# Attention's mask products on 64 rows, two side by side, in two turns around the values' products

## The chip, the cores and the metric

One Trainium2 chip, all 8 NeuronCores. Each core runs the same program on its own two of the 16 sequences and nothing is exchanged between cores. The metric is the device time of the slowest core, in microseconds (us).

## The reference

A hybrid decoder layer: a token mixer (sparse attention beside a Mamba-2 scan), then an MLP. What matters here is the attention, cut to its core:

```python
score = sum_h w[t,h] * relu(q_idx[t,h] . k_idx[s])          # indexer, 4 heads
idx = top_k(causal(score), 256)                              # 256 keys for each query
logits = q . k[idx] * 64**-0.5 + rel_bias[t5_bucket(t - s)]  # 8 heads, 2 key/value heads
out = softmax(logits) @ v[idx]
```

Sequences have 2048 tokens, the model 1024 channels, heads 64 channels.

## The kernel before

The work goes in pairs of query blocks of 128 tokens: 16 pairs `p`, 8 for each of a core's two sequences. Nothing is gathered. The indexer writes scores `S2`, VectorE finds each query's threshold by a bisection of 26 steps that counts the scores over it (`stage_T`, L1302), and L1323 writes a mask `negm` (queries on the partitions, keys along the row) that is 0 for a chosen key and -30000 for another. Attention (`stage_AT`) is dense over all key tiles `j` up to the query block `i`; the mask is added to the logits on TensorE.

One step of `stage_AT` on TensorE, for a key tile `j` and a query block:

- L673: two products of the keys with the queries, one for each key/value head `g`, each 64 rows deep (rows 0 to 63 and 64 to 127) and 512 columns wide (4 heads x 128 queries), into the banks `ab(0)` and `ab(1)`. They wait for `a_E`, the exponential of the step before, which frees these two banks.
- L676: two products of 128 rows and 512 columns that add the mask: the stationary operand is a 128x128 tile of `negm`, the moving one is the identity four times (`I4`).
- L680: on the two tiles nearest the diagonal, two more that add the relative bias `B8`. The last of these products signals `p_qk`.
- L692: the values' products of the step before (`j - 1`), 128 rows and 512 columns, into `ab(2)` and `ab(3)`.

ScalarE waits for `p_qk` and takes the exponential of both banks in one instruction (L1012). After the last tile it copies the sums and values out of `ab(2)` and `ab(3)` (L1016 to L1021).

The order of the whole program is written out in the list `order`, one for all engines. For pair `p` it first weaves the indexer's products of `p` (`stage_I`, L651 and L653) with the MLP's up products of pair `p - 2` (`stage_U`, L840) and half of the scan of `p - 1` (`stage_X`); then `stage_T` of `p` stands for VectorE, and beside it TensorE has the attention steps of `p - 1` woven with the 16 down products of `p - 2` (`stage_D`, L853), then the rest of the scan, the output projection (L818) and the input projections of `p + 1` (L565 and others):

```python
            order += weave(weave(s_I(p), up), s_X(p - 1, 0, 10)) + cut("T", p, 1)
            both = weave(s_AT(p - 1), dn)
            h = len(both) // 2
            order += weave(both[0:h], s_X(p - 1, 10, 19))
            order += weave(both[h:], cut("AN", pa, 2) + cut("SN", p, 1))
            order += cut("F", p - 2, 1) + s_third(p, p - 1, pa)
```

Pair `q` of a sequence (0 to 7) has 4q + 5 attention steps: 4q + 3 with key products and 2 that have the values' products alone (one behind each query block). Over both sequences 272 steps have key products. `dn` has 16 entries, so for small `q` each attention step has a down product behind it, and for large `q` two attention steps often stand next to each other. Below, "round p" is what `order` has for pair `p`.

Of the kernel before, what the change touches and what calls it, by code (L numbers as in the profile page):

```python
# [141 lines left out]
def build(nseq=2, nt=16):  # L142
# [37 lines left out]
    def take(dt, shape):  # L180
        nfree = int(np.prod(shape[1:]))
        nbytes = (nfree * _DT_SIZE[dt] + 63) // 64 * 64
        off = cur[0]
        cur[0] += nbytes
        assert cur[0] <= AW * 4, f"arena overflow {cur[0]} > {AW * 4}"
        v = arena[:, off // 4:(off + nbytes) // 4]
        if dt != F32:
            v = v.bitcast(dt)
        v = v[:, 0:nfree]
        if len(shape) == 3:  # L190
            v = v.rearrange("p (a b) -> p a b", a=shape[1])
        elif len(shape) == 4:
            v = v.rearrange("p (a b c) -> p a b c", a=shape[1], b=shape[2])
        if shape[0] < 128:
            v = v[0:shape[0]]
        return v
# [12 lines left out]
    ident_bf = take(BF16, [128, 128])  # L209
    negl_bf = take(BF16, [128, 128])  # L210
    I4 = ident_bf.unsqueeze(1).broadcast_to([128, 4, 128])
# [4 lines left out]
    B8 = take(BF16, [128, 2, 8, 128])  # L216
# [49 lines left out]
    qT = [take(BF16, [128, 4, 256]) for _ in range(2)]  # L266
# [9 lines left out]
    negm = take(BF16, [128, 2, L])  # L276
# [51 lines left out]
    def ab(k, n=1):  # L328
        return al[:, k * 512:(k + n) * 512]
# [18 lines left out]
    AU = [0]  # L348
# [11 lines left out]
    def slot(p):  # L360

        return (p % NPS + NPS * (p // NPS)) % (NPS + 1)
# [12 lines left out]
    def sem(name):  # L375
        return es.enter_context(nc.semaphore(name))
# [23 lines left out]
    p_idx, a_relu, v_S, v_max, v_T, v_w, v_cnt, v_uw, v_th, v_thp, v_tf, v_negm = (  # L400
        sem("p_idx"), sem("a_relu"), sem("v_S"), sem("v_max"), sem("v_T"), sem("v_w"), sem("v_cnt"), sem("v_uw"),
        sem("v_th"), sem("v_thp"), sem("v_tf"), sem("v_negm"))
    p_qk, a_E, p_pv, a_lnS, a_rec, a_osb, o_mixA = (
        sem("p_qk"), sem("a_E"), sem("p_pv"), sem("a_lnS"), sem("a_rec"), sem("a_osb"), sem("o_mixA"))
    o_dtin, a_dt, o_a, p_cs, a_cst, a_ex, o_dte, o_negcs, a_dte, o_ddt = (
# [62 lines left out]
    for p in range(NP + 2):  # L468
# [18 lines left out]
        elif p == 1:  # L487
            n = order.index(("T", 1, 0))
            order[at:n] = weave(order[at:n], cut("W", 0, NW + 3)[14:])
            n = order.index(("T", 1, 0))  # L490
# [44 lines left out]
    def tensor(e):  # L535
        pe = Queue(e)
        a_free = [(bar["act"], 0)] * 4
# [119 lines left out]
        def stage_AT(p, k):  # L657
            i0 = 2 * p % nt
            a = 0 if k <= i0 + 1 else 1
            i, j, u = i0 + a, k - a * (i0 + 2), 2 * p + a  # L660

            def tile_at(j):
                return 2 * slot(p - p % NPS + j // 2) + j % 2

            if j <= i:
                n, js = AU[u] + j, tile_at(j)
                pe.wait_ge(a_q, 2 * (p + 1))
                pe.wait_ge(a_k, p + 1)
                pe.wait_ge(v_negm, u + 1)
                for g in range(2):  # L670
                    pe.wait_ge(*a_free[g])
                for g in range(2):
                    e.matmul(out=ab(g), lhsT=kT[g * 64:(g + 1) * 64, js * 128:(js + 1) * 128],  # L673
                             rhs=qT[p % 2][g * 64:(g + 1) * 64, :, a * 128:(a + 1) * 128], start=True, stop=False)
                for g in range(2):
                    mm = e.matmul(out=ab(g), lhsT=negm[:, a, j * 128:(j + 1) * 128], rhs=I4,  # L676
                                  start=False, stop=(i - j > 1))
                if i - j <= 1:
                    for g in range(2):
                        mm = e.matmul(out=ab(g), lhsT=ident_bf, rhs=B8[:, i - j, 4 * g:4 * g + 4, :],  # L680
                                      start=False, stop=True)
                mm.then_inc(p_qk, 1)
                a_free[0] = a_free[1] = (a_E, n + 1)
            if j > 0:
                n = AU[u] + j - 1
                if j == 1:
                    pe.wait_ge(a_v, 3 * (p + 1))
                    for g in range(2):
                        pe.wait_ge(*a_free[2 + g])
                pe.wait_ge(a_E, n + 1)  # L690
                for g in range(2):
                    mm = e.matmul(out=ab(2 + g), lhsT=v1[:, tile_at(j - 1), 64 * g:64 * g + 128], rhs=E_sb[n % 2][:, g, :],  # L692
                                  start=(j == 1), stop=(j == i + 1))
                mm.then_inc(p_pv, 1)
                a_free[2] = a_free[3] = (a_osb, 2 * (u + 1))

        def stage_S(p, k):
            xk = xbcT
# [161 lines left out]
        for st, p, k in order:  # L860
            if st == "A":
                stage_A(p, k)
            elif st == "I":
                stage_I(p, k)
            elif st == "AT":
                stage_AT(p, k)
            elif st == "S":
                stage_S(p, k)
            elif st == "X":
                stage_X(p, k)  # L870
            elif st == "O":
                stage_O(p, k)
            elif st == "O2":
                stage_O2(p, k)
            elif st == "U":
                stage_U(p, k)
            elif st == "D":
                stage_D(p, k)
# [765 lines left out]

    block = es.enter_context(nc.Block())
    block.tensor(tensor)
    block.scalar(scalar)
    block.vector(vector)
# [51 lines left out]
```

## Time and profile before

| | us |
|---|---|
| three runs | 2891.55, 2896.64, 2935.21 (median 2896.64) |
| profiled execution | 2886.81 |
| its span on the slowest core | 2885.3 |
| spans of the 8 cores | 2867.4 to 2885.3 |

The profile is of the slowest core. Busy times are sums over the span; an engine can be busy without setting the end. A row of the timeline merges instructions of one line that follow each other, and gives the start, the time from the first start to the last end, and in brackets how long the engine had been idle and what ended that.

### The profile page before, as it was taken

What the parts mean: (1) busy time and instruction counts of PE and PEld (TensorE: products, weight loads), DVE (VectorE), ACT (ScalarE), POOL (GpSimd) and SP (SyncE); (2) the same over time, 40 slices, a digit from 0 to 9 for tenths busy, and PEclk for the clock granted to TensorE, in tenths of its full rate; (3) what the DMA queues carried; (4) which work ended last, traced back from release to release, by engine and by line L of the source; (5) the groups of instructions that cost most, each with busy time, mean ns of one, the idle gap of its engine ahead of it and who ended that gap; (6) DMA issues with size and microseconds to landing.
All of it is one profiled execution on the core that took longest, in us unless ns stands there. A gap on an engine that the chain in (4) does not pass through costs nothing.

```text
span 2885.3 us, 46660 instructions; the slowest of 8 cores (2867.4 to 2885.3 us)
## 1 busy us (share of the span) xinstructions
PE 2220.3 (77%) x14629; PEld 1362.1 (47%) x14629; DVE 1903.9 (66%) x3147; ACT 1546.7 (54%) x2771; POOL 1150.2 (40%) x916
## 2 busy tenths in 40 slices
PE   1553788978788887878878798989788787882967
PEld 0331546464554635436346465556463634531525
DVE  1128275878889999998005466687989999998000
ACT  3234456565665656555555555566566555543541
POOL 1015344445372513615236363636262433612533
PEclk9875899999898998989989899999999999996989
DMA  9889965555454535436346656565463534421446
GB/s 287 277 272 190 204 217 191 197 187 183 164 169 161 183 117 176 139 127 204 108 140 197 212 176 212 176 212 176 169 196 133 195 120 161 146 95 66 139 153 212
DMA packets 159634, 507.61 MB, mean 176 GB/s; under 512 B 15521, under 2 KB 45217, under 8 KB 156322
## 3 DMA queue, kind: packets, MB, share of 16 engines
q1 hardware_dynamic: 148354, 489.42, 51.9%
q0 software_dynamic: 11040, 15.21, 3.4%
q8 instruction: 124, 2.03, 0.3%
q14 instruction: 116, 0.95, 0.1%
HBM read 480.45 MB, written 42.99 MB: 181 GB/s over the span
## 4 chain that ended last, share of the span: by engine, by line
DVE 34%; PE 32%; ACT 11%; issue 9%; DMA 6%; POOL 4%; SPq 2%; DVEq 1%; ACTq 0%; POOLq 0%
DVE arena L1302 21%; PE be L853 8%; DVE arena L1269 6%; PE be L840 6%; PE be L565 5%; PE be L818 3%; PE al L676 2%; DVE arena L1309 2%; DMA arena<-wblk 2%; DMA arena<-x 2%; DVE arena L1305 2%; PE al L692 2%; DVE arena L1311 1%; PE al L673 1%; SPq L1606 1%
## 5 line engine op out<-in xcount | busy, mean ns | idle before, releaser
L1302 DVE TENSOR_SCALAR_CACHE_REDUCE arena<-arena 128x384 int8<-128x384 f32 (+6 forms) x728 | 1045.6, 1473 | 0.8 <-issue 0.8
L1269 DVE SCALAR_TENSOR_TENSOR arena<-arena 128x512 f32<-128x512 f32 (+3 forms) x320 | 363.6, 1145 | 361.5 <-ACT arena L999 338.2
L840 PE MATMUL be<-arena 128*128 128x256 bf16 x4096 | 497.7, 280 | 14.1 <-ACT arena L1159 6.6
L853 PE MATMUL be<-arena 128*128 128x512 bf16 x2048 | 489.7, 387 | 5.5 <-DMA arena<-wblk 5.0
L1012 ACT ACTIVATE arena<-al 128x1024 bf16<-128x1024 f32 x272 | 278.0, 1022 | 375.8 <-PE al L676 243.4
L1479 POOL TENSOR_TENSOR arena<-arena 128x512 bf16<-128x512 f32 x256 | 309.9, 1217 | 386.8 <-ACT arena L1159 386.2
L840 PEld LDWEIGHTS be<-arena 128*128 128x128 bf16 x4096 | 400.4, 100 | 94.6 <-issue 37.6
L565 PE MATMUL be<-arena 128*128 128x256 bf16 x2048 | 272.7, 300 | 108.7 <-ACT arena L1132 89.7
L853 PEld LDWEIGHTS be<-arena 128*128 128x128 bf16 x2048 | 204.2, 100 | 253.2 <-issue 28.5
L565 PEld LDWEIGHTS be<-arena 128*128 128x128 bf16 x2048 | 218.8, 108 | 164.1 <-issue 117.2
L1159 ACT ACTIVATE arena<-be 128x512 f32<-128x512 f32 x256 | 152.6, 597 | 179.2 <-PE be L840 164.1
L673 PE MATMUL al<-arena 64*128 64x512 bf16 x544 | 109.5, 396 | 149.4 <-ACT arena L1012 116.7
L1462 POOL TENSOR_TENSOR arena<-arena 128x512 bf16<-128x512 f32 x32 | 40.6, 1269 | 407.9 <-ACT arena L1021 407.9
L1309 DVE TENSOR_TENSOR arena<-arena 128x2 f32<-128x2 f32 x364 | 144.4, 397 | 65.1 <-DVE arena L1305 65.1
L999 ACT ACTIVATE arena<-al 128x1024 f32<-128x1024 f32 (+3 forms) x160 | 143.5, 898 | 80.4 <-DVE arena L1269 79.8
L692 PE MATMUL al<-arena 128*128 128x512 bf16 x544 | 169.3, 394 | 3.3 <-ACT arena L1012 3.3
L676 PE MATMUL al<-arena 128*128 128x512 bf16 x544 | 171.2, 397 | 0.0
L673 PEld LDWEIGHTS al<-arena 64*128 64x128 bf16 x544 | 28.8, 93 | 255.4 <-issue 254.5
L1305 DVE SCALAR_TENSOR_TENSOR arena<-arena 128x2 f32<-128x2 f32 x364 | 118.6, 326 | 39.6 <-DVE arena L1302 1.8
L818 PE MATMUL be<-arena 128*128 128x512 bf16 x512 | 128.8, 415 | 6.0 <-ACT arena L1107 5.9
L1311 DVE TENSOR_TENSOR arena<-arena 128x2 f32<-128x2 f32 x364 | 106.3, 292 | 39.8 <-DVE arena L1309 2.4
L1470 POOL TENSOR_TENSOR arena<-arena 128x1024 f32<-128x1024 f32 x32 | 75.1, 2346 | 143.0 <-ACT arena L1132 143.0
(183 smaller groups left out, 3190.1 us busy)
## 6 DMA issues: line engine op xcount, KB each, us to landing
arena<-wblk SPq DMA_DIRECT2D x752, 512.0 KB, 4.6
arena<-x SPq DMA_DIRECT2D x64, 512.0 KB, 4.8
arena<-w_up SPq DMA_DIRECT2D x16, 1024.0 KB, 12.1
out<-arena SPq DMA_DIRECT2D x32, 512.0 KB, 3.0
arena<-w_in SPq DMA_DIRECT2D x8, 1408.0 KB, 14.5
wblk<-arena SPq DMA_DIRECT2D x16, 512.0 KB, 12.3
wblk<-w_down POOLq DMA_DIRECT2D x16, 512.0 KB, 50.0
wblk<-arena POOLq DMA_DIRECT2D x8, 704.0 KB, 14.2
```

Of the source, the lines that this page charges most:

```text
L565: mm = e.matmul(out=bb(bank)[:, col:col + 256], lhsT=wv[:, kc, c0:c0 + 128], rhs=uT[:, kc, :], start=(kc == 0), stop=(kc == 7))
L676: mm = e.matmul(out=ab(g), lhsT=negm[:, a, j * 128:(j + 1) * 128], rhs=I4, start=False, stop=(i - j > 1))
L692: mm = e.matmul(out=ab(2 + g), lhsT=v1[:, tile_at(j - 1), 64 * g:64 * g + 128], rhs=E_sb[n % 2][:, g, :], start=(j == 1), stop=(j == i + 1))
L818: mm = e.matmul(out=bb(2 * a + nh), lhsT=mixT[:, 4 * cg + c4, a * 128:(a + 1) * 128], rhs=w[:, c4, :], start=(cg == 0 and c4 == 0), stop=( ...
L840: mm = e.matmul(out=bb(k % 2)[:, f * 256:(f + 1) * 256], lhsT=wv[:, kc, f * 128:(f + 1) * 128], rhs=hnT[:, kc, :], start=(kc == 0), stop=( ...
L853: mm = e.matmul(out=bb(2 * a + nh), lhsT=aT[:, 4 * fg + f4, a * 128:(a + 1) * 128], rhs=w[:, f4, :], start=(fg == 0 and f4 == 0), stop=(fg ...
L1012: e.activation(out=flat(E_sb[n % 2]), in_=ab(0, 2), func=AF.Exp, scale=0.125).then_inc(a_E, 1)
L1269: e.scalar_tensor_tensor(out=Sc, in0=rr[n % 2][:, half, 0:wd], scalar=wI[p % 2][:, a, h:h + 1], in1=pert[:, c:c + wd] if h == 0 else Sc, o ...
L1302: e.tensor_scalar(out=junk8[:, a, 0:n], in0=S2[:, a, 0:n], scalar1=thr[:, a:a + 1], scalar2=None, op0=ALU.is_ge, op1=ALU.add, accum_out=cn ...
L1305: e.scalar_tensor_tensor(out=uw, in0=cnt, scalar=float(topk) - 0.5, in1=wtab[:, :, k], op0=ALU.is_ge, op1=ALU.mult).then_inc(v_uw, 1)
L1309: e.tensor_tensor(out=thr, in0=uw, in1=thp, op=ALU.add).then_inc(v_th, 1)
L1479: e.tensor_tensor(out=aT[:, 2 * k:2 * k + 2, :].rearrange("p a b -> p (a b)"), in0=r32[k % 2], in1=r32[k % 2], op=ALU.mult).then_inc(o_aT, 1)
```

## The change

The mask's product of a step is cut along its rows (the queries). Rows 0 to 63 of the mask tile only reach the first 64 queries of each head, and rows 64 to 127 only the other 64, so a product on 64 rows needs 64 of each head's 128 columns. Four products of 64 rows and 256 columns take the place of two of 128 rows and 512 columns. In the first turn bank 0 gets rows 0 to 63 and bank 1 gets rows 64 to 127; in the second turn the other way round. Between the turns stand the values' products of the step before. The second turn waits for a new semaphore, `p_half`, that the first turn's last product raises. The relative bias and the signal `p_qk` move behind the second turn.

```diff
+            def mask_rows(turn):
+                for g in range(2):
+                    r = 64 * (g ^ turn)
+                    mm = e.matmul(out=ab(g).rearrange("p (c t) -> p c t", c=4)[:, :, r:r + 64],
+                                  lhsT=negm[r:r + 64, a, j * 128:(j + 1) * 128], rhs=I4[r:r + 64, :, r:r + 64],
+                                  start=False, stop=True, skip_group_check=True)
+                return mm
+
             if j <= i:
...
                 for g in range(2):
                     e.matmul(out=ab(g), lhsT=kT[g * 64:(g + 1) * 64, js * 128:(js + 1) * 128],
-                             rhs=qT[p % 2][g * 64:(g + 1) * 64, :, a * 128:(a + 1) * 128], start=True, stop=False)
-                for g in range(2):
-                    mm = e.matmul(out=ab(g), lhsT=negm[:, a, j * 128:(j + 1) * 128], rhs=I4,
-                                  start=False, stop=(i - j > 1))
-                if i - j <= 1:
-                    for g in range(2):
-                        mm = e.matmul(out=ab(g), lhsT=ident_bf, rhs=B8[:, i - j, 4 * g:4 * g + 4, :],
-                                      start=False, stop=True)
-                mm.then_inc(p_qk, 1)
-                a_free[0] = a_free[1] = (a_E, n + 1)
+                             rhs=qT[p % 2][g * 64:(g + 1) * 64, :, a * 128:(a + 1) * 128], start=True, stop=True)
+                mask_rows(0).then_inc(p_half, 1)
             if j > 0:
...
                 mm.then_inc(p_pv, 1)
                 a_free[2] = a_free[3] = (a_osb, 2 * (u + 1))
+            if j <= i:
+                n = AU[u] + j
+                pe.wait_ge(p_half, n + 1)
+                mm = mask_rows(1)
+                if i - j <= 1:
+                    for g in range(2):
+                        mm = e.matmul(out=ab(g), lhsT=ident_bf, rhs=B8[:, i - j, 4 * g:4 * g + 4, :],
+                                      start=False, stop=True, skip_group_check=True)
+                mm.then_inc(p_qk, 1)
+                a_free[0] = a_free[1] = (a_E, n + 1)
```

In the changed kernel the lines are L682 (keys), L669 (mask, both turns), L693 (values), L703 (bias) and L864 (down products). The order of the other engines' instructions stays as it is. On TensorE, two attention steps that stand next to each other in round 8, before:

```order
L853 MATMUL be<-arena 128x512 x7
L673 MATMUL al<-arena 128x512 [waits a_E]
L673 MATMUL al<-arena 128x512
L676 MATMUL al<-arena 128x512 x2
L692 MATMUL al<-arena 128x512 x2
L673 MATMUL al<-arena 128x512 [waits a_E]
L673 MATMUL al<-arena 128x512
L676 MATMUL al<-arena 128x512 x2
L692 MATMUL al<-arena 128x512 x2
```

and in the changed kernel, the same two steps:

```order
L864 MATMUL be<-arena 128x512 x7
L682 MATMUL al<-arena 128x512 [waits a_E]
L682 MATMUL al<-arena 128x512
L669 MATMUL al<-arena 128x4x64 x2
L693 MATMUL al<-arena 128x512 x2
L669 MATMUL al<-arena 128x4x64 [waits p_half]
L669 MATMUL al<-arena 128x4x64
L682 MATMUL al<-arena 128x512 [waits a_E]
L682 MATMUL al<-arena 128x512
L669 MATMUL al<-arena 128x4x64 x2
L693 MATMUL al<-arena 128x512 x2
L669 MATMUL al<-arena 128x4x64 [waits p_half]
```

The values' products used to stand behind the product that releases ScalarE's exponential; now they stand ahead of it. The first tile of a query block has no values' products, so there both turns and the wait follow each other directly. At the start of round 8, before:

```order
L673 MATMUL al<-arena 128x512 [waits a_k,v_negm,a_relu]
L673 MATMUL al<-arena 128x512
L676 MATMUL al<-arena 128x512 x2
L756 MATMUL be<-arena 128x512 [waits a_r32]
L759 MATMUL be<-arena 128x128 x4
```

and in the changed kernel (L767 and L770 are the scan's products that were L756 and L759):

```order
L682 MATMUL al<-arena 128x512 [waits a_k,v_negm,a_relu]
L682 MATMUL al<-arena 128x512
L669 MATMUL al<-arena 128x4x64 x2
L669 MATMUL al<-arena 128x4x64 [waits p_half]
L669 MATMUL al<-arena 128x4x64
L767 MATMUL be<-arena 128x512 [waits a_r32]
L770 MATMUL be<-arena 128x128 x4
```

Two products became four, with the wait for the first two between them.

## Rows read from the trace of the kernel before

**Rows 1.** The page's head.

```profile
span 2885.3 us, 46660 instructions; the slowest of 8 cores (2867.4 to 2885.3 us)
```

**Rows 2.** The chain that ended last, by engine, from the page.

```profile
DVE 34%; PE 32%; ACT 11%; issue 9%; DMA 6%; POOL 4%; SPq 2%; DVEq 1%; ACTq 0%; POOLq 0%
```

**Rows 3.** Busy time by stretch: rounds 5 to 7, and round 8's attention.

```profile
core 1: us, PE busy (x) PEld busy (x) DVE busy (x) ACT busy (x) POOL busy (x), PEclk, DMA share, GB/s
788.00:1347.00 559.00, 461.08 (x3015) 276.40 (x3015) 511.43 (x676) 324.80 (x569) 230.38 (x174) 0.92 0.47 156
1347.00:1464.00 117.00, 95.77 (x520) 45.12 (x517) 13.02 (x15) 57.89 (x93) 35.05 (x31) 0.96 0.37 127
```

**Rows 4.** Where VectorE's mask ends and TensorE's next indexer product starts, rounds 5 and 6.

```profile
954.13 0.39 PE L651 MATMUL al<-arena 64*128 64x512 bf16 x2
...
959.69 2.51 DVE L1323 TENSOR_SCALAR arena<-arena 128x1408 bf16<-128x1408 f32 x2 [0.18 <-DVE arena L1316]
...
1136.19 0.39 PE L651 MATMUL al<-arena 64*128 64x512 bf16 x2
...
1144.21 3.93 DVE L1323 TENSOR_SCALAR arena<-arena 128x1664 bf16<-128x1664 f32 x2 [0.18 <-DVE arena L1316]
```

**Rows 5.** Timeline of TensorE and ScalarE in round 8, two neighbouring attention steps.

```profile
1401.17 0.39 PE L673 MATMUL al<-arena 64*128 64x512 bf16 x2
1401.49 0.60 PE L676 MATMUL al<-arena 128*128 128x512 bf16 x2
...
1402.25 1.02 ACT L1012 ACTIVATE arena<-al 128x1024 bf16<-128x1024 f32 x1 [1.99 <-PE al L676]
...
1403.42 0.39 PE L673 MATMUL al<-arena 64*128 64x512 bf16 x2 [0.89 <-ACT arena L1012]
...
1404.18 0.59 PE L692 MATMUL al<-arena 128*128 128x512 bf16 x2
...
1404.62 1.89 PE L853 MATMUL be<-arena 128*128 128x512 bf16 x8
...
1406.44 0.39 PE L673 MATMUL al<-arena 64*128 64x512 bf16 x2
```

**Rows 6.** Timeline of TensorE, 64-row products of 256 columns next to each other.

```profile
1539.72 0.28 PE L651 MATMUL al<-arena 64*128 64x256 bf16 x2
1539.84 0.27 PE L653 MATMUL al<-arena 64*128 64x256 bf16 x2
1540.05 0.39 PE L788 MATMUL be<-arena 128*128 128x256 bf16 x2
```

**Rows 7.** Timeline in round 4, an attention step with a down product behind it.

```profile
688.00 0.39 PE L673 MATMUL al<-arena 64*128 64x512 bf16 x2
...
689.51 1.02 ACT L1012 ACTIVATE arena<-al 128x1024 bf16<-128x1024 f32 x1 [2.15 <-PE al L680]
...
691.45 0.39 PE L673 MATMUL al<-arena 64*128 64x512 bf16 x2
```

**Rows 8.** L673's waits: whole span, then 788 to 1347, then 2108 to 2664.

```profile
L673 PE MATMUL al<-arena x544: 372/386/606, 225.6 to 2769.0; 64*128 64x512 bf16 x182
...
  ACT arena L1012: 116.7, 88
...
L673 PE MATMUL al<-arena x138: 372/386/605, 826.2 to 1268.3; 64*128 64x512 bf16 x138
...
  ACT arena L1012: 31.0, 27
...
L673 PE MATMUL al<-arena x138: 372/386/606, 2145.5 to 2587.8; 64*128 64x512 bf16 x138
...
  ACT arena L1012: 28.4, 27
```

**Rows 9.** Granted clock in two stretches of round 8.

```profile
1374.00:1406.00 32.00, 26.94 (x134) 10.48 (x133) 0.00 (x0) 15.01 (x19) 10.69 (x10) 1.00 0.31 99
1418.00:1424.00 6.00, 4.12 (x11) 1.14 (x12) 0.00 (x0) 3.89 (x7) 0.89 (x2) 0.53 0.25 79
```

More of the change, by code:

```diff
@@ L402, in build @@
         sem("v_th"), sem("v_thp"), sem("v_tf"), sem("v_negm"))
+    p_half = sem("p_half")
     p_qk, a_E, p_pv, a_lnS, a_rec, a_osb, o_mixA = (
```

## The prediction

> **What bounds the kernel now.** I read the page's head first [rows 1], then the chain of waits by engine [rows 2]. No single engine owns the span: VectorE and TensorE hold a third of the chain each. The next view, busy time by stretch, shows where each of them does [rows 3]. In rounds 5 to 7 VectorE is busy for 511 of 559 us: it is in the bisection, and TensorE has room. In round 8 VectorE has 13 us of work in 117, and TensorE with its 96 us decides. The chain divides the same way: it runs on VectorE from about 788 to 1347 us and from 2108 to 2664 us (rounds 5 to 7 and 13 to 15), and on TensorE with ScalarE in rounds 1 to 4, 8 to 12 and 16. Attention of pair p - 1 stands in round p. So pairs with 19, 23 and 27 key steps lie under VectorE, and pairs with 3, 7, 11, 15 and 31 lie where TensorE decides: 67 key steps in a sequence, 134 of the 272.
>
> How much room TensorE has under VectorE is read where its next indexer product starts against where VectorE finishes its mask: 954.1 against 959.7 in round 5, so 5.6 us, and 1136.2 against 1144.2 in round 6, so 8.0 us [rows 4].
>
> **The step before, piece by piece.** From start to start in the timeline of round 8 [rows 5]: key products to mask 0.32 us (1401.17 to 1401.49); from the key products to the values' products 0.76 (1403.42 to 1404.18), so the mask takes 0.44; values' products to the down product behind them 0.44; down products to the next key products 1.82. A full product of 512 columns is therefore worth 0.22, eight of them 1.74, and 0.08 of the 1.82 is what going over to 64-row products costs. The two key products lie on top of each other: two products of 512 columns one behind the other would take 0.44, and these are done in 0.32. Since one such width is 0.22, going back to 128 rows costs 0.10.
>
> The nearest rows for the new products are the indexer's 64-row products of 256 columns [rows 6]. Two pairs stand there next to each other: the second starts 0.12 behind the first (no change of rows between them), and the 128-row product behind them starts 0.21 after that, of which 0.11 is the width and 0.10 again the way back.
>
> The Trainium skill has this as a rule: "TensorEngine Tiling (Array Packing)", section "Key Properties", says that changing the tiling mode, and not just the tile, drains TensorE. The trace agrees, with 0.08 us on the way in and 0.10 on the way out. It speaks against this change, which goes in and out twice in a step where the old one did once; without such a rule the same sum would give a step that is 0.18 us shorter.
>
> **The change, part by part.** TensorE's own time for an ordinary step (key products to whatever follows):
> - before: 0.32 + 0.44 + 0.44 = 1.20 us;
> - after: key products 0.22, since 64-row products follow; first turn 0.11 and way back 0.10; values' products 0.44; way in 0.08; second turn 0.11 and way back 0.10. Together 1.16 us.
>
> So what halving the columns saves (0.44 to 0.22) is spent on the second change of rows (0.18), and 0.04 us is left. That the new output is written in four pieces of 64 columns is shown by no row. Its bounds: at best as the pair of 256 columns here (0.11 a turn), at worst as a whole pair of 512 (0.22 a turn), which would add 0.22 us a step. I take the former, the nearest row in shape.
>
> The wait on `p_half`: a product of 256 columns ends 0.28 us after its start [rows 6], and an engine's end is followed by TensorE's next product after 0.15 (exponential 1402.25 + 1.02 = 1403.27, key products at 1403.42 [rows 5]). So the second turn could start 0.43 us after the first. The values' products and the two changes put it 0.11 + 0.10 + 0.44 + 0.08 = 0.73 behind anyway: the wait costs nothing where they stand between. If TensorE could not take its next instructions in while it waits, up to 0.4 us a step would show; the other end is zero, as a wait can't hasten anything. I take zero. On the first tile of a query block there is no cover: 0.22 + 0.43 + 0.21 = 0.86 against 0.32 + 0.44 = 0.76, so +0.10.
>
> The exponential is the part that matters. Before, it started 1.08 us after the step's key products, and 0.16 after the mask products' end at 1402.09 [rows 5]. The mask was done ahead of the values' products, which ran under it. Now the second turn starts 0.22 + 0.21 + 0.44 + 0.08 = 0.95 after the key products, ends 0.28 later, and with 0.16 on top the exponential starts at 1.39: 0.31 us later. Queued behind it on ScalarE are the next exponentials and copies, and the next key products on TensorE wait for it because there is one pair of banks.
>
> Where a down product stands between two steps this is hidden. In round 4 [rows 7] the exponential ends at 690.53, and the next key products start at 691.45: 0.77 us are free after the 0.15 of the signal. Where steps are neighbours it isn't: TensorE already idles 0.89 us for it [rows 5]. The key products waited for the exponential 88 times [rows 8], 27 times in rounds 5 to 7 and 27 in rounds 13 to 15. That leaves 34 where TensorE decides, about half of them in round 8.
>
> The sum, where TensorE decides:
> - 34 waits that grow by 0.31: +10.5 us;
> - the other 100 key steps at -0.04: -4.0;
> - of these, 20 are first tiles and cost +0.10 instead of -0.04: +2.8.
>
> Under VectorE 27 waits of 0.31 make 8.4 us over three rounds, less than 3 a round on average, against 5.6 and 8.0 of room: nothing. VectorE, GpSimd and the DMAs keep their instructions and their order, and the weights are asked for in the same order on SyncE. In all about +9 us: 2886.8 for the profiled execution becomes 2896. That execution was 10 us under the median of the three runs (2896.64); the two lower runs have a mean of 2894. On that footing I say 2903 us.
>
> **Rivals.**
> - *Slower, by the wait.* The mechanism is at the second turn: TensorE holds its queue for `p_half` and the values' products don't cover that, or the halves don't run side by side. At 0.4 us a step, 134 steps cost 54 us, and in rounds 5 to 7 and 13 to 15 the 19 to 27 steps of a round cost 8 to 11 us plus the 3 from above, some 3 to 5 us more than the room in each, so about 20 more: with the 9 some 2975 us. It decides, by more than 2%, from about 0.3 us a step. For it: a self-wait is in no row. Against: the 0.43 and 0.73 above.
> - *Slower, by the clock.* At 1418 to 1424 us, around a wait of 2.8 us, the granted clock is 0.53 [rows 9], the level of 1.2 GHz; in 1374 to 1406, with a 0.89 us gap in each pair of steps, it stays at 1.00. If gaps of 1.2 us took it down through round 8, its 96 us of products would grow by up to 60 and rounds 6, 7, 14 and 15 would lose their room: 2960 to 3000 us.
> - *Wide halves.* Written in pieces, a turn takes the whole 0.22: 0.22 a step, 134 times, makes +29, and with the 9 and some lost room 2935 us.
> - *Faster.* The change of rows is hidden in the new order, since two halves in a row keep TensorE fed. A step is then 0.2 us shorter, -20 us on 100 steps, and the waits still cost +7: 2881 us. Against it: the same 0.08 and 0.10 stand at every place in rows 5 and 6. More than 2% (58 us) is out of its reach, as all 544 mask products together are busy for some 120 us of start-to-start time and less than half of that is on the chain.
> - *No change at all*, if what waits for TensorE in each round is held by something else: 2894 us. It lies inside the forecast's own range.
>
> **How the numbers follow.** The forecast (with no change beside it) has 0.72, wide halves 0.09, faster 0.11, the wait 0.05, the clock 0.03. A measurement of this kernel can tell about 2% from no change. Faster by over 2% gets 0.01, slower by over 2% the wait's and the clock's 0.08, within 2% the rest, 0.91. The forecast's own range is 2890 to 2915; to hold the time 8 times in 10 it reaches down to the faster case at 2882 and up towards the wide halves, 2930.
>
> **What the changed profile would show.** Right: in round 8 two neighbouring steps are some 0.3 us longer, with idle time of about 1.2 us instead of 0.89 ahead of L682; ScalarE's exponential starts about 1.39 us after the key products; values' products start 0.21 after the first turn; the round ends some 5 us later in its own terms; rounds 5 to 7 end where they ended, relative to their start. L669's products show 0.28 us each, in overlapping pairs. Wrong: any idle time ahead of L669's second turn behind values' products (the wait), a first turn that takes 0.2 us before the way back (wide halves), a granted clock near 0.5 through round 8, or exponentials that don't start later.

## The result, and the profile after

The changed kernel takes 2911.0 us (median of 20 runs) against 2898.0 us for the kernel before in 20 runs on the same chips. The ratio is 1.0046, with a 95% interval of 1.0028 to 1.0064: slower by 13 us, and by 8 to 19 with the interval. The forecast was +9, with 2903 us as its time.

The page of the changed kernel is that of core 0, the slowest. Its head and its costliest groups of attention (group rows: count, then busy us and mean ns of one, then idle time ahead and what ended it):

```profile
span 2923.5 us, 47906 instructions; the slowest of 8 cores (2886.7 to 2923.5 us)
...
PE 45%; ACT 17%; DVE 15%; issue 10%; DMA 6%; POOL 4%; SPq 1%; ACTq 0%; DVEq 0%; POOLq 0%
...
L1023 ACT ACTIVATE arena<-al 128x1024 bf16<-128x1024 f32 x272 | 278.1, 1022 | 426.8 <-PE al L669 280.1
L682 PE MATMUL al<-arena 64*128 64x512 bf16 x544 | 112.2, 406 | 147.9 <-ACT arena L1023 133.7
L669 PE MATMUL al<-arena 64*128 64x256 bf16 x1088 | 159.7, 287 | 4.9 <-PE al L669 4.8
```

The chain has moved from VectorE to TensorE and ScalarE [rows 2]. Part of that is not the kernel's doing: near its end core 0 had a granted clock of 0.78, where core 5 has 0.96 in the same stretch and core 1 of the kernel before 0.97. Here are busy times by stretch, first that stretch on core 0, and then core 5 (the core with the shortest span) in rounds 5 to 7, in round 8 and in 32 us of round 8's attention:

```profile
2670.00:2790.00 120.00, 111.53 (x644) 54.10 (x654) 2.41 (x2) 54.61 (x90) 42.93 (x39) 0.78 0.36 118
```

```profile
core 5: us, PE busy (x) PEld busy (x) DVE busy (x) ACT busy (x) POOL busy (x), PEclk, DMA share, GB/s
788.50:1349.30 560.80, 454.09 (x3120) 263.49 (x3121) 511.17 (x676) 323.51 (x566) 226.77 (x172) 0.92 0.46 154
1349.30:1470.30 121.00, 96.51 (x597) 42.93 (x594) 13.44 (x12) 56.86 (x91) 38.07 (x34) 0.94 0.39 127
1380.00:1412.00 32.00, 25.70 (x152) 8.69 (x150) 0.00 (x0) 13.42 (x16) 10.38 (x9) 1.00 0.28 91
```

Core 5 is the one to compare. Against [rows 3] TensorE does the same work in round 8 (96.5 us for 95.8), and the round is longer. In the middle of it the clock stays at 1.00, the level of 2.4 GHz, as in [rows 9]; over the whole round it is 0.94, before 0.96 [rows 3].

The timeline of two neighbouring attention steps in round 8, TensorE of core 5, answers to [rows 5]:

```profile
1456.79 0.39 PE L682 MATMUL al<-arena 64*128 64x512 bf16 x2
1457.02 0.27 PE L669 MATMUL al<-arena 64*128 64x256 bf16 x2
1457.22 0.60 PE L693 MATMUL al<-arena 128*128 128x512 bf16 x2
1457.76 0.28 PE L669 MATMUL al<-arena 64*128 64x256 bf16 x2
1459.37 0.39 PE L682 MATMUL al<-arena 64*128 64x512 bf16 x2 [1.32 <-ACT arena L1023]
1459.58 0.29 PE L669 MATMUL al<-arena 64*128 64x256 bf16 x2
1459.80 0.60 PE L693 MATMUL al<-arena 128*128 128x512 bf16 x2
1460.34 0.28 PE L669 MATMUL al<-arena 64*128 64x256 bf16 x2
1460.56 1.90 PE L864 MATMUL be<-arena 128*128 128x512 bf16 x8
```

and ScalarE beside the first of them:

```profile
1458.20 1.02 ACT L1023 ACTIVATE arena<-al 128x1024 bf16<-128x1024 f32 x1 [1.58 <-PE al L669]
```

Read it as the prediction did. Key products to first turn: 0.21 to 0.23 us. First turn to values' products: 0.20 to 0.22. Values' products to second turn: 0.54. Second turn to what follows: 0.22. The second of the two steps is 1.19 us of TensorE (1459.37 to 1460.56), before 1.20. The exponential starts 1.41 us after the key products (1456.79 to 1458.20), before 1.08. From key products to key products it is 2.58 us (1456.79 to 1459.37), before 2.25 [rows 5]. Nothing idles ahead of the second turn: the row of 1457.76 has no bracket.

The waits of the key products, whole span and round 8, core 5 (in the brackets of words: us, times):

```profile
L682 PE MATMUL al<-arena x544: 372/386/607, 221.7 to 2769.0; 64*128 64x512 bf16 x182
...
  ACT arena L1023: 138.5, 90
...
L682 PE MATMUL al<-arena x62: 372/386/605, 1372.1 to 1468.4; 64*128 64x512 bf16 x62
...
  ACT arena L1023: 22.5, 16
```

In round 8 the kernel before has as many waits on the same core, and they hold 6.2 us less (on its core 1 too they are 16 and hold 16.3 us):

```profile
L673 PE MATMUL al<-arena x62: 372/386/606, 1366.4 to 1460.2; 64*128 64x512 bf16 x62
...
  ACT arena L1012: 16.3, 16
```

Where the time went is seen from round to round. I take the start of the mask instruction on VectorE (L1323, after the change L1334) as the mark between rounds; on core 1 before it stands at 959.7 and 1144.2 around round 6, for instance [rows 4]. The table has the median over the cores of the time from mark to mark, in us (round 16 runs to the end). It includes all experiments, which are told below.

| kernel | round 5 | 6 | 7 | 8 | 16 | whole, against before |
|---|---|---|---|---|---|---|
| before | 168.2 | 184.5 | 202.9 | 113.9 | 221.7 | |
| after | 169.1 | 188.4 | 203.2 | 121.0 | 224.2 | 1.0046 |
| exp_later | 166.6 | 186.4 | 199.4 | 127.7 | 223.4 | 1.0061 |
| both_ahead | 165.1 | 188.4 | 205.0 | 115.1 | 223.9 | 1.0084 |
| halves_neighbours | 166.2 | 188.4 | 200.2 | 123.0 | 223.9 | 1.0064 |
| halves_covered | 170.9 | 184.6 | 201.5 | 117.3 | 221.2 | 1.0021 |
| halves_q4 | 164.7 | 188.4 | 198.4 | 117.1 | 221.6 | 1.0002 |
| halves_q5 | 168.2 | 187.9 | 202.9 | 113.9 | 221.2 | (no ratio) |
| halves_q6 | 168.2 | 184.5 | 203.3 | 115.6 | 220.9 | 1.0010 |
| halves_q7 | 168.2 | 185.8 | 202.2 | 118.5 | 224.5 | 1.0044 |
| first_turn_only | 167.7 | 180.6 | 203.2 | 102.2 | 211.0 | 0.9899 |
| down_split | 166.4 | 186.1 | 200.1 | 103.1 | 219.4 | 0.9959 |
| down_split_halves | 167.6 | 190.1 | 200.6 | 113.9 | 223.3 | 1.0020 |

After the change round 6 is 3.9 us longer, round 8 7.1 and round 16 2.5: 13.5 in all. Rounds 5 and 7 add 1.2, and rounds 9 to 15 add up to 1196.8 us before and 1194.1 after. Rounds 1 to 4 scatter by 8 us between the cores before and by up to 13 after, and are not read; the medians of rounds 3 and 4 are each 2.9 us longer, so some of the loss may lie there. The other rounds are not sharp either: each row is one profiled execution, and the cores of one execution often fall into groups. Rounds 6, 7 and 8 before are 184.5, 202.9 and 113.9 us on four cores, but 187.0, 201.3 and 113.9 on two.

In some executions a die runs at a lower granted clock and takes longer, so ratios compare only executions without that (halves_q5 has a single one, and so no ratio), and halves_q6 is read on cores 4 to 7, the undisturbed die of its profile.

### The profile page after: what moved, and what is told of

It reads as the page before. It is cut to its first block, busy times and chain, and to the rows that moved or that the text cites. A ratio compares the mean times of both kernels' runs of the same rounds, so it can differ in the third digit from the quotient of the medians.

```text
span 2923.5 us, 47906 instructions; the slowest of 8 cores (2886.7 to 2923.5 us)
## 1 busy us (share of the span) xinstructions
PE 2248.9 (77%) x15059; PEld 1336.2 (46%) x15173; DVE 1895.9 (65%) x3147; ACT 1547.0 (53%) x2771; POOL 1149.7 (39%) x916
## 4 chain that ended last, share of the span: by engine, by line
PE 45%; ACT 17%; DVE 15%; issue 10%; DMA 6%; POOL 4%; SPq 1%; ACTq 0%; DVEq 0%; POOLq 0%
PE be L864 12%; PE be L851 7%; DVE arena L1313 7%; PE be L566 7%; DVE arena L1280 5%; PE al L693 4%; PE be L829 4%; DMA arena<-wblk 3%; ACT arena L1023 2%; PE al L682 2%; PE al L669 2%; DMA arena<-x 2%; PE be L770 1%; PE be L629 1%; POOL arena L1490 1%
## 5 line engine op out<-in xcount | busy, mean ns | idle before, releaser
L1280 DVE SCALAR_TENSOR_TENSOR arena<-arena 128x512 f32<-128x512 f32 (+3 forms) x320 | 362.7, 1142 | 368.0 <-ACT arena L1010 345.0
L864 PE MATMUL be<-arena 128*128 128x512 bf16 x1987 | 507.5, 402 | 11.1 <-DMA arena<-wblk 5.4
L851 PE MATMUL be<-arena 128*128 128x256 bf16 x4096 | 507.2, 283 | 10.1 <-DMA arena<-wblk 4.6
L566 PE MATMUL be<-arena 128*128 128x256 bf16 x2048 | 278.9, 304 | 107.7 <-ACT arena L1143 89.4
L864 PEld LDWEIGHTS be<-arena 128*128 128x128 bf16 x2048 | 198.8, 102 | 254.5 <-issue 82.5
L682 PE MATMUL al<-arena 64*128 64x512 bf16 x544 | 112.2, 406 | 147.9 <-ACT arena L1023 133.7
L693 PE MATMUL al<-arena 128*128 128x512 bf16 x515 | 170.2, 410 | 10.1 <-ACT arena L1023 5.2
L1010 ACT ACTIVATE arena<-al 128x1024 f32<-128x1024 f32 (+3 forms) x160 | 143.6, 899 | 57.3 <-DVE arena L1280 54.5
L669 PE MATMUL al<-arena 64*128 64x256 bf16 x1088 | 159.7, 287 | 4.9 <-PE al L669 4.8
L682 PEld LDWEIGHTS al<-arena 64*128 64x128 bf16 x544 | 28.8, 93 | 244.9 <-issue 243.9
L1316 DVE SCALAR_TENSOR_TENSOR arena<-arena 128x2 f32<-128x2 f32 x364 | 110.5, 304 | 39.6 <-DVE arena L1313 1.8
L829 PE MATMUL be<-arena 128*128 128x512 bf16 x496 | 123.9, 413 | 9.3 <-ACT arena L1118 6.2
```

What stands on the lines that cost most here:

```text
L566: mm = e.matmul(out=bb(bank)[:, col:col + 256], lhsT=wv[:, kc, c0:c0 + 128], rhs=uT[:, kc, :], start=(kc == 0), stop=(kc == 7))
L669: mm = e.matmul(out=ab(g).rearrange("p (c t) -> p c t", c=4)[:, :, r:r + 64], lhsT=negm[r:r + 64, a, j * 128:(j + 1) * 128], rhs=I4[r:r + ...
L829: mm = e.matmul(out=bb(2 * a + nh), lhsT=mixT[:, 4 * cg + c4, a * 128:(a + 1) * 128], rhs=w[:, c4, :], start=(cg == 0 and c4 == 0), stop=( ...
L851: mm = e.matmul(out=bb(k % 2)[:, f * 256:(f + 1) * 256], lhsT=wv[:, kc, f * 128:(f + 1) * 128], rhs=hnT[:, kc, :], start=(kc == 0), stop=( ...
L864: mm = e.matmul(out=bb(2 * a + nh), lhsT=aT[:, 4 * fg + f4, a * 128:(a + 1) * 128], rhs=w[:, f4, :], start=(fg == 0 and f4 == 0), stop=(fg ...
L1280: e.scalar_tensor_tensor(out=Sc, in0=rr[n % 2][:, half, 0:wd], scalar=wI[p % 2][:, a, h:h + 1], in1=pert[:, c:c + wd] if h == 0 else Sc, o ...
```

## The experiments

Every kernel has its ratio against the kernel before on its own chip. Rounds are those of the table.

**exp_later.** The kernel before, with one line of ScalarE changed, so that the exponential waits for the values' products too:

```diff
-                act.wait_ge(p_pv, n - 1)
+                act.wait_ge(p_pv, n)
```

> The kernel before with one change on ScalarE alone: the exponential of a step also waits for the values' products that stand behind the mask's products in the same step. TensorE's instructions are those of before. Theory A (the change costs because the exponential starts later where nothing covers it): the exponential starts 0.44 us later than before, so each of the key products' waits grows by 0.44; 34 of them in rounds 1 to 4, 8 to 12 and 16, and the 14 of round 7, whose lateness TensorE carries into round 8: (34 + 14) x 0.44 = +21 us, perhaps 3 more where rounds 5 and 6 use up their room: +20 to +25 us, idle time of 1.3 us ahead of the key products in round 8. Theory B (the change costs TensorE's own time: two more changes of rows and the wait on its own semaphore): nothing, within 2 us of before.

2915.9 against 2900.8 us, ratio 1.0061 (1.0046 to 1.0077): +18 us. Timeline of round 8, core 5:

```profile
1402.02 0.59 PE L692 MATMUL al<-arena 128*128 128x512 bf16 x2
...
1402.71 1.02 ACT L1012 ACTIVATE arena<-al 128x1024 bf16<-128x1024 f32 x1 [0.69 <-PE al L692]
...
1403.88 0.39 PE L673 MATMUL al<-arena 64*128 64x512 bf16 x2 [1.27 <-ACT arena L1012]
```

A later exponential alone, with the old products, makes a loss of this size (13 to 22 us with the interval, where 20 to 25 were expected). The mechanism of the forecast is there, and it is enough by itself.

**both_ahead.** The changed kernel with both turns (and the bias) ahead of the values' products, so that nothing covers the wait between them:

```diff
                 mask_rows(0).then_inc(p_half, 1)
+                pe.wait_ge(p_half, n + 1)
+                mm = mask_rows(1)
...
             if j > 0:
...
-            if j <= i:
-                n = AU[u] + j
-                pe.wait_ge(p_half, n + 1)
-                mm = mask_rows(1)
```

> The mask in halves of 64 rows, both turns ahead of the values' products with the wait on p_half between them, so the values' products run under the exponential again. Theory A: the exponential starts 0.22 + 0.43 + 0.28 + 0.16 = 1.09 us after the key products, as before (1.08), so the waits don't grow; TensorE's own step is 0.22 + 0.43 + 0.21 + 0.44 = 1.30 against 1.20, which costs 0.10 on about 100 steps that no wait covers and on some of round 7: about +10 us. If the halves or the self-wait cost more than I read (theory B: at least 0.2 us a step more), +25 us and more, and idle time of more than 0.2 us ahead of the second turn.

2921.9 us, ratio 1.0084 (1.0071 to 1.0096): +24 us, more than the 10 expected. That is the size of theory B, but without the idle time that B names; the step itself came out as in theory A, here core 5 in round 8:

```profile
1413.72 0.39 PE L682 MATMUL al<-arena 64*128 64x512 bf16 x2 [0.89 <-ACT arena L1021]
1413.93 0.28 PE L669 MATMUL al<-arena 64*128 64x256 bf16 x2
1414.37 0.28 PE L669 MATMUL al<-arena 64*128 64x256 bf16 x2
1414.59 0.60 PE L689 MATMUL al<-arena 128*128 128x512 bf16 x2
```

The second turn starts 0.44 us after the first, against the 0.43 that the prediction worked out for a wait without cover. The exponential is early again, the idle time ahead of key products is back at 0.89, and round 8 is only 1.2 us longer than before. The loss is spread over the other rounds instead. It is likely that of the covered steps, where TensorE pays for the bare wait at every step and nothing is won by an early exponential, but no run here takes those steps alone. The two places have each its price: the values' products hide the wait and delay the exponential.

**halves_neighbours and halves_covered.** The changed form in some steps alone. Steps with a down or up product behind them are covered, 205 of 272; the 67 others have another attention step or a scan product next:

```diff
-                mask_rows(0).then_inc(p_half, 1)
+                if (p, k) not in covered:
+                    mask_rows(0).then_inc(p_half, 1)
+                else:
...
```

The second kernel has `in` for `not in`. The others of each keep the old form.

> The changed form in only those 67 of the 272 key steps behind which the next attention step follows with no up or down product between; the other 205 keep the form of before. Theory A: these hold nearly all of the loss: 15 in round 8 at 0.33 = 5 us, 11 in round 7 whose lateness passes into round 8 (3.6), 5 in round 16 and 4 in round 4 (3): +9 to +12 us. Theory B: the loss goes with the count of changed steps, 67 of 272: +3 us.

> The changed form only in the 205 key steps that have an up or down product behind them, the form of before in the 67 others. Theory A: the exponential is hidden there, and TensorE's own time is the same within 0.02 us a step: -2 to +3 us against before. Theory B: 205 of 272 of the loss, +10 us.

Neighbours: 2914.0 us, 1.0064 (1.0037 to 1.0091), +18 us, with +9.1 in round 8 and +3.9 in round 6. Covered: 2907.8 us, 1.0021 (1.0009 to 1.0034), +6 us, with +3.4 in round 8 and nothing in round 6. So a quarter of the steps makes a loss as large as the whole change does, more than the 9 to 12 expected of it. The covered steps fit neither of their theories: they are not free, and the forecast's 4 us of gain in such steps is not there. The two losses add up to 24 us where the whole change costs 13, so they are no shares of it.

**halves_q4 to halves_q7.** The changed form in one pair of each sequence: pair q = 4, whose attention lies in rounds 5 and 13, up to q = 7, in rounds 8 and 16. The edit is the one above with `p % NPS == 5` (or 4, 6, 7) for the condition.

> The changed form only in the last pair of each sequence (rounds 8 and 16), 62 of the 272 key steps. Theory A: round 8 is 6 to 7 us longer by its 16 waits, as in the changed kernel (121.0 against 113.9 us from mask to mask, median of the cores), round 16 some 2.5 longer, rounds 1 to 7 as before: +8 to +10 us. If half of round 8's loss in the changed kernel came from TensorE entering late out of round 7, round 8 is only 3 to 4 us longer here.

2908.4 us, 1.0044 (1.0025 to 1.0063): +13 us. Round 8 grows by 4.6 and round 16 by 2.8. The first is the prediction's "some 5 us later in its own terms". The kernel as a whole lost more than these two rounds (13 us, 7 to 18 with the interval, for 7.4). It leaves 2.5 of round 8's 7.1 us, and all of round 6's, without a cause: round 6 is 183 to 185 us on four cores here and 187 to 188 on four, much the groups of the kernel before. The next three look for it.

> The changed form stands only in the pairs whose attention lies in rounds 5 and 13. Theory A (round 6's loss is handed down from round 5, where TensorE's room ahead of VectorE's mask fell from 6.7 to 2.8 us): room of round 5 about 3 us, round 6 longer by 2 to 4 us. Theory B (round 6's own): room of round 5 the same 3 us, but round 6 within 1 us of before's 184.5. Rounds 8 and 16 as before in both; the whole 0 to +4 us.

> The changed form stands only in the pairs whose attention lies in rounds 6 and 14; every other step is the kernel before's. What is open is the 3.9 us that round 6 lost in the changed kernel. Theory A (lateness handed down: TensorE's longer steps of round 5 eat the room in which the indexer's scores were early, and VectorE starts its bisection's work later): round 6 here keeps the time of before, 184.5 us within 1, because round 5 is untouched. Theory B (round 6's own: its later exponentials let GpSimd's work fall beside VectorE's two-element instructions at other moments): round 6 grows here by 2 to 4 us all the same. Both expect no more than 1 us in round 14 and round 8 within 3 us of before; the whole 0 to +5 us.

> The changed form stands only in the pairs whose attention lies in rounds 7 and 15; round 8's steps are the kernel before's. Theory A (TensorE leaves round 7 later by its 14 waits at 0.43 us, 6 us at most, and the tail of round 8 can't make it up): first key products of round 8 later, round 8 longer by 2 to 4 us though no step of it is changed, round 16 by 1 to 2. Theory B (round 8's loss is wholly its own waits): round 8 within 1.5 us of before. Room ahead of the mask of round 7 falls from 16.5 by 2 to 5 us in both; the whole 0 to +6 us.

Pair 4 costs nothing that can be measured: 2899.0 against 2899.6 us, 1.0002 (0.9978 to 1.0026). Round 5 is 3.5 us shorter and rounds 6 and 8 longer, and rounds 5 to 8 together take 668.6 us for 669.5. With pair 5 changed, round 6 is longer by 3.4 us though round 5 is as before: a loss of round 6's own, theory B of its expectation. It is 187.1 to 187.9 us on all eight cores. With pair 6 changed (1.0010, 0.9965 to 1.0055) round 8 is 1.7 us longer, though none of its steps is changed, and round 7 by 0.4: theory A, a little under its range.

Pair 4 shows more than its sum, though. On five of its eight cores round 6 takes 188.4 to 188.7 us, on the other three 184.8 to 184.9. On the five, TensorE's first indexer product starts 1.7 us ahead of the mask instruction that ends round 5, on the three 4.2. The prediction read this distance as TensorE's room (5.6 us, [rows 4]). The changed kernel has the 1.7 us on cores 0, 1, 3 and 5, here core 5:

```profile
955.96 0.39 PE L652 MATMUL al<-arena 64*128 64x512 bf16 x2
...
957.64 1.88 DVE L1334 TENSOR_SCALAR arena<-arena 128x1408 bf16<-128x1408 f32 x2 [0.18 <-DVE arena L1327]
...
962.26 1.60 DVE L1280 SCALAR_TENSOR_TENSOR arena<-arena 128x512 f32<-128x512 f32 x2 [1.21 <-ACT arena L1010]
965.40 15.10 DVE L1280 SCALAR_TENSOR_TENSOR arena<-arena 128x512 f32<-128x512 f32 x12 [1.53 <-ACT arena L1010]
```

VectorE (L1280 adds up the indexer's scores) waits twice for ScalarE's relu of the next products (L1010), 2.7 us in all. Where the distance is 3.8 us or more, on the other cores of both kernels, these two waits are not there. With pair 4 as before (halves_q5 to halves_q7) no core is under 3.0 us, but one core of the kernel before is, at 0.1, and its round 6 takes 190.4 us. So theory A of pair 4's expectation holds for round 6 on these cores; that whole rounds 5 to 8 still don't get longer there comes from a shorter round 5 and a shorter round 7 (198.4 us).

In halves_q5 these waits are absent. Where its 3.4 us lie is seen in the bisection's 26 x 3 instructions on 2 numbers a row (L1305, L1309, L1311; in halves_q5 L1329, L1333, L1335). Busy time of L1311 and of L1335 in round 6, core 1 (where the round is 2.6 us longer), first the kernel before:

```profile
core 1: us, DVE busy (x), PEclk, DMA share, GB/s
959.70:1144.20 184.50, 4.95 (x26) 0.92 0.47 155
```

```profile
968.90:1156.00 187.10, 6.99 (x26) 0.91 0.45 151
```

The same 26 instructions take 2.0 us longer, those of L1309 another 1.3 (10.26 to 11.60), and those of L1305 0.2 less. The counting of L1302 takes 102.64 and 102.63. What a slow one of them looks like, in the kernel before at the end of round 6, with GpSimd's row beside it:

```profile
1142.15 0.87 DVE L1305 SCALAR_TENSOR_TENSOR arena<-arena 128x2 f32<-128x2 f32 x1
1143.19 0.16 DVE L1309 TENSOR_TENSOR arena<-arena 128x2 f32<-128x2 f32 x1 [0.17 <-DVE arena L1305]
1143.46 0.16 DVE L1311 TENSOR_TENSOR arena<-arena 128x2 f32<-128x2 f32 x1
```

```profile
1141.96 1.04 POOL L1479 TENSOR_TENSOR arena<-arena 128x512 bf16<-128x512 f32 x1 [15.38 <-ACT arena L1159]
```

The first instruction starts while GpSimd works, takes 0.87 us and ends at 1143.02, just behind GpSimd's end at 1143.00; the next two start beside nothing on GpSimd and take 0.16. In round 6 of the kernel before five cores have 10 of over 0.5 us and three have 12, and these three need 187.0 to 190.4 us (the last with late scores besides); in the changed kernel all eight have 12 or 13. Later products on TensorE make later work for GpSimd, and so it would meet other instructions of VectorE. No run here moved GpSimd's work alone, so that step is read from the rows and not tested.

**first_turn_only.** The changed kernel without the second turn. It leaves out the mask for half of each head's queries. It also gives the signal ahead of the values' products again, so its time shows the second turn and the delay together.

```diff
-                pe.wait_ge(p_half, n + 1)
-                mm = mask_rows(1)
```

> The changed kernel without the second turn: the mask of the queries 64 to 127 is left out for the first four heads and that of the queries 0 to 63 for the others; the first turn (and the bias) stands ahead of the values' products and signals. It shows what mask products of half the columns and no second change of rows are worth where they are free of the delay. Theory A: the exponential starts 0.22 + 0.28 + 0.16 = 0.66 us after the key products, 0.42 earlier than before, so the 34 waits where TensorE decides shrink by 0.42 (-14 us), TensorE's step is 0.22 + 0.21 + 0.44 = 0.87, 0.33 shorter, on 100 covered steps (-33 us), with some of that held by other waits: -30 to -47 us, round 8 about 7 us shorter by its waits and 5 by its covered steps. A rival by which the mask's products are hidden anyway: less than 10 us.

2866.5 us, 0.9899 (0.9875 to 0.9923): -29 us against before, at the near end of what was expected. Round 8 is 18.8 us shorter than with both turns. Even with half of the mask gone and an earlier exponential the kernel gains only 1%; a complete mask that cost as little as this one turn should bring no more than that.

**down_split.** If the wait ahead of neighbouring steps is what costs, it should pay to cover it. In the kernel before, a down product's 8 matmuls are cut into 4 and 4 where two attention steps stand next to each other behind it (50 places), and the second four move between the two:

```diff
-        def stage_D(p, k):
+        def stage_D(p, k, w, blocks_of):
...
-            for a in range(2):
+            for a in blocks_of:
...
+                if [x[0] for x in own[n + 1:n + 3]] == ["AT", "AT"]:
+                    stage_D(p, k, w, (0,))
+                    later = (p, k, w, (1,))
```

> The kernel before, with a down product's two halves of four products set on either side of the first of two neighbouring attention steps (50 places), on TensorE alone. The same products, but the exponential of each of the two steps is now covered by four products (0.87 us) and the values' products. Theory A (what counts is the exponential that nothing covers): the gap of 0.89 us ahead of the second key products closes to about 0.1, a pair of steps in round 8 goes from 5.27 to 4.5 us; 15 pairs in round 8 make -11.5 us, round 16 and rounds 4 and 12 another -4 to -6; under VectorE nothing: -13 to -18 us against before. Theory B (TensorE's own time decides): no change, 0 to +2.

> The same split of the down products in the changed kernel. Theory A: key products to key products now takes what the exponential needs in the changed form, 2.57 us, in both steps of a pair, as values' products and four down products (2.15 with the step) don't cover it: 5.14 a pair against 4.5 in the same split of the kernel before. So the changed form costs twice as much here as without the split: 0.64 a pair, 10 us in round 8, 3 in round 16, 2 to 4 in round 7 and 4: -3 to +3 us against before, and 13 to 18 us over down_split. Theory B: the same difference as between the unsplit kernels, 13 us at most, with no growth in idle time ahead of the key products.

2886.7 against 2896.6 us: 0.9959 (0.9944 to 0.9974), 12 us faster than before where 13 to 18 were expected, and so faster than both kernels. Round 8, core 5, first a pair that is covered now, then the waits that are left in the round (16 of 16.3 us before):

```profile
1408.18 0.59 PE L692 MATMUL al<-arena 128*128 128x512 bf16 x2
1408.61 1.03 PE L852 MATMUL be<-arena 128*128 128x512 bf16 x4
1409.66 0.39 PE L673 MATMUL al<-arena 64*128 64x512 bf16 x2
```

```profile
L673 PE MATMUL al<-arena x62: 372/386/606, 1380.3 to 1461.4; 64*128 64x512 bf16 x62
...
  ACT arena L1023: 7.8, 6
```

The four matmuls are worth 0.87 us, just what the wait was (0.89), no idle time is left behind them, and round 8 falls from 113.9 to 103.1. With the changed mask on top the same kernel takes 2905.4 us, 1.0020 (0.9999 to 1.0041), and round 8 is back at 113.9. Its waits in that round:

```profile
L682 PE MATMUL al<-arena x62: 372/387/607, 1377.6 to 1467.2; 64*128 64x512 bf16 x62
...
  ACT arena L1034: 15.6, 24
```

Four matmuls cover 0.89 us of idle time, but not 1.32: there are 24 short waits where down_split has 6. The later exponential costs 19 us here. That is more than the 13 in the kernel that the change was made in, as expected, though the intervals of the two overlap; round 8 alone shows it better, with 10.8 us for 7.1.

## Why the prediction was right, and which step missed

- **The cause and the sign** are as forecast. Key products wait as often as before in round 8 (16 times) and longer (22.5 us for 16.3), and exp_later makes the loss without any new product.
- **TensorE's own step**: 1.16 forecast, 1.19 measured, 1.20 before. The turns cost their 0.11 and the ways back their 0.10. The way in shows as 0.10 and not 0.08, as values' products to second turn is 0.54. The prediction's 0.08 came from eight products taken as 1.74, and at its 0.22 each they are 1.76; its rows are good to some hundredths. The second change of rows is paid in full: the forecast's sum without it would have been a step of 0.98 us. That agrees with the Trainium skill's rule that a change of tiling mode drains TensorE ("TensorEngine Tiling (Array Packing)", section "Key Properties"). The gain of 0.04 a step shrank to 0.01, and the term of -4 us over 100 steps was never seen: halves_covered, which changes the covered steps alone, is 6 us slower.
- **The exponential**: 1.39 us after the key products forecast, 1.41 measured. Key products to key products grew by 0.33, forecast 0.31. The idle time itself grew by 0.43 (0.89 to 1.32): it counts from the end of the step's last product, and that is now the second turn, 1.25 us after the key products, where it was the values' products, 1.36 after.
- **The self-wait** costs nothing where the values' products cover it, and 0.44 us from turn to turn where they don't. On the first tile (rows of core 5, round 8, below) the step is 0.88 us, forecast 0.86.

```profile
1418.03 0.39 PE L682 MATMUL al<-arena 64*128 64x512 bf16 x2
1418.26 0.27 PE L669 MATMUL al<-arena 64*128 64x256 bf16 x2
1418.68 0.28 PE L669 MATMUL al<-arena 64*128 64x256 bf16 x2 [0.15 <-PE al L669]
1418.91 1.89 PE L864 MATMUL be<-arena 128*128 128x512 bf16 x8
```

- **The step that missed** is "Under VectorE 27 waits of 0.31 make 8.4 us over three rounds, less than 3 a round on average, against 5.6 and 8.0 of room: nothing". Round 6 grew by 3.9 us and round 8 by more than its own waits, and the loss came in three ways. First, the room was not all free to spend. At 1.7 us of it VectorE already waits 2.7 us for scores (rows of round 6 above), on four of the changed kernel's cores; on them VectorE's idle time in round 6 grew by 2.7 us and its busy time by 1.2. Second, VectorE's own small instructions ran slower beside GpSimd, in rounds where VectorE is the chain: in round 6 those of the bisection take 26.2 to 26.8 us in halves_q5 and 26.0 to 27.3 in the changed kernel, and 23.0 to 23.4 on five cores of the kernel before. Third, pair 6 lengthened round 8 by 1.7: TensorE comes out of round 7 later, and in round 8 it decides, so what it is behind counts from there on. Its room ahead of the mask at the end of round 7 falls from 16.5 to 13.5 us in halves_q6 and in the changed kernel alike. The rows show the lag: the same scan products (L790, in the kernel before L779) start 2.2 us behind the mask after the change, and 0.8 us ahead of it in the kernel before.

Timeline of TensorE, core 5, after the change (mask at 1349.35), then before (mask at 1344.58):

```profile
1351.56 0.40 PE L790 MATMUL be<-arena 128*128 128x64 bf16 x8
```

```profile
1343.79 0.40 PE L779 MATMUL be<-arena 128*128 128x64 bf16 x8
```

- **The sum**: rounds 8 and 16 by their own steps +7.4 (halves_q7: 4.6 and 2.8), handed down to rounds 7 and 8 +2.1 (halves_q6), pair 5 in round 6 +3.4 (halves_q5), pair 4 -0.9. Together +12.0, where the comparison measured +13 (8 to 19). That they meet so well is in part luck: each term is the median of one profile whose cores differ by some us, the whole times of these kernels are known to 5 to 13 us either way, and that of halves_q7 grew by 13 and not by 7.4. The forecast's +9 is near for a mixed reason too. Its term of 10.5 for the waits is of the right kind and, for round 8, of the right size (16 waits, 6.2 us); it added a gain of 4 that didn't come, and it had nothing for rounds 6 and 7.
- **The rivals**: the wait and the clock fall, by the row without a bracket at 1457.76 and the 1.00 at 1380 to 1412 (0.94 for 0.96 over the round). Wide halves falls too: first turn to values' products is 0.20 to 0.22, the width's 0.11 and the way back, and not 0.32. The faster case falls because the changes of rows are paid in full. "No change at all" falls too, as the interval (1.0028 to 1.0064) leaves out 1.

What stays open: the second sequence has the same pairs in rounds 13 to 15 and lost nothing there. In round 14 VectorE waits for scores on four cores as in round 6 (3.3 us and more of idle time behind the mask, before 0.7), and the round is hardly longer (186.0 to 186.8 us on these, before 186.1). In round 6 three cores of the kernel before take the longer time and then a shorter round 7 (201.3 us for 202.9). Which cores do so seems to hang on how the engines meet, and no run here sets that by itself. So how round 6's loss divides between late scores and slow small instructions is read, not tested. It is also open why halves_neighbours, with a quarter of the steps, lost no less than the whole change.

## What to carry to other kernels

Ahead of a product that releases another engine, an instruction can be paid twice: in its own time and in the other engine's start. So place the filler behind the signal, and choose its length by the idle time that it has to cover (0.87 us of down products against 0.89). Room under another engine is not a discount. Ask how early the engine that decides needs its second and third piece of input, and not only the first; in which round the late engine decides again; and which small instructions of the engine that decides run slower beside work that you push later.

## What the runs showed of the hardware

- VectorE's instructions on 128x2 in the bisection take 0.16 us where GpSimd is idle at their start: on core 5 of the kernel before 876 of 1092, none over 0.17 us. Of the 216 that start beside a GpSimd instruction 178 take longer, 1.05 us at the median, and they end 0.02 us after it does. After the change 170 of 205 are slow, 1.10 us at the median.
- Two 64-row products on different rows, written in pieces of 64 columns into two banks, cost no more than the whole ones of [rows 6]: a turn of 256 columns takes 0.11 us of TensorE.
- VectorE's sums of the indexer's scores wait for late scores when TensorE's first indexer product is 1.7 us ahead of the mask instruction, and not when it is 3.8 us or more ahead.
- A wait of TensorE on its own product's signal costs 0.15 us behind the product's end (1418.68 in the rows above), and 0.42 to 0.44 from start to start at 256 columns.
